# A five-layer transformer pass on one core: order of work in the stage tails and in the attention loops

## The diff under test

Four things. In the tails, the second block goes unit by unit over both column halves (before: all units for one half, then all for the other), and ScalarE and VectorE split one weight unit ahead of the hand-over and gather block 1's first half behind it. In the loops of a0, c, a1, d and x, VectorE makes the lower halves one unit later in its order. In c, both blocks of transposed p share bank 6, which the turned outputs now use too, and the values get bank 7. In c, VectorE scales the outputs of job n behind the softmax of job n + 2.

```diff
# TensorE, close
-                for c in range(2):
-                    for s in left[1]:
+                for s in left[1]:
+                    for c in range(2):
...
# TensorE, turn_p
+                one = st == "c"
                 for kb in range(blocks):
-                    clear(6 + kb)
+                    bk, c0 = (6, 2 * P * kb) if one else (6 + kb, 0)
+                    if kb == 0 or not one:
+                        clear(bk)
...
-                    tr.then_inc(*turned.next((st, "p", n, kb)))
-                    emptied[6 + kb] = [(act_step, (st, "pT", n, kb))]
+                    if kb == blocks - 1 or not one:
+                        tr.then_inc(*turned.next((st, "p", n, kb)))
+                    emptied[bk] = [(act_step, (st, "pT", n, kb))]
# TensorE, mixer_ac: out_turn bank 7 -> 6, values of c bank 6 -> 7
-                            emptied[6] = [(dve_step, (st, "o", n))]
+                            emptied[7] = [(dve_step, (st, "o", n))]
# ScalarE, close (VectorE the same with lo_to)
-                gather(st, 1, 0)
+                last = u0 + total + 3
+                hi_to(last - len(tail) + 1)
                 if st != STAGES[-1]:
                     hand_on(st, 0)
-                last = u0 + total + 3
-                hi_to(last - len(tail) + 1)
+                gather(st, 1, 0)
                 gather(st, 1, 1)
# VectorE, mixer_ac
+                def outputs(n):
+                    e.wait_ge(*pool_step.at((st, "o rsqrt", n)))
+                    for q in range(2):
+                        d = e.scalar_tensor_tensor(a.o[:, n % 2, q * P:(q + 1) * P], half(7)[:, q * P:(q + 1) * P], a.cst[:, n % 2, q:q + 1],
+                                                   a.gn[:, :], op0=ALU.mult, op1=ALU.mult)
+                    d.then_inc(*dve_step.next((st, "o", n)))
...
-                            lo_to(u0 + 4 + n // 2 + 4)
+                            lo_to(u0 + 4 + n // 2 + 3)
...
-                            lo_to(uo + n[0] + 4)
+                            lo_to(uo + n[0] + 3)
...
+                        if n >= 2:
+                            outputs(n - 2)
...
-                            e.wait_ge(*pool_step.at((st, "o rsqrt", n)))
-                            for q in range(2):
-                                d = e.scalar_tensor_tensor(a.o[:, r, q * P:(q + 1) * P], half(6)[:, q * P:(q + 1) * P], s[:, q:q + 1], a.gn[:, :],
-                                                           op0=ALU.mult, op1=ALU.mult)
-                            d.then_inc(*dve_step.next((st, "o", n)))
+                            if n >= 6:
+                                outputs(n)
# VectorE, mixer_d and mixer_x: each lo_to of the loop one unit less, as above
```

More of the change, by code:

```diff
@@ L553, in turn_p @@
                 e.wait_ge(*dve_step.at((st, "p", n)))
+                one = st == "c"
                 for kb in range(blocks):
-                    clear(6 + kb)
+                    bk, c0 = (6, 2 * P * kb) if one else (6 + kb, 0)
+                    if kb == 0 or not one:
+                        clear(bk)
                     for i in range(slots):
-                        tr = e.transpose(half(6 + kb)[:, i * P:(i + 1) * P], soft.p[:, n % 2, i, kb * P:(kb + 1) * P], ident[:, :])
-                    tr.then_inc(*turned.next((st, "p", n, kb)))
-                    emptied[6 + kb] = [(act_step, (st, "pT", n, kb))]
+                        tr = e.transpose(half(bk)[:, c0 + i * P:c0 + (i + 1) * P], soft.p[:, n % 2, i, kb * P:(kb + 1) * P], ident[:, :])
+                    if kb == blocks - 1 or not one:
+                        tr.then_inc(*turned.next((st, "p", n, kb)))
+                    emptied[bk] = [(act_step, (st, "pT", n, kb))]
             def heads_to_rows(st, n, b, values_of):
@@ L580, in out_turn @@
                 def out_turn(n):
-                    turn(a.o[:, n % 2, :], (st, "o", n), (7,), 2, [[(dve_step, (st, "o", n))]])
-                    emptied[7] = [(x_lo_full, ((st, "o", n), 0))]
+                    turn(a.o[:, n % 2, :], (st, "o", n), (6,), 2, [[(dve_step, (st, "o", n))]])
+                    emptied[6] = [(x_lo_full, ((st, "o", n), 0))]
                 def out_ready(s, b):
@@ L614, in mixer_ac @@
                             out_turn(n - 1)
-                        clear(6)
+                        clear(7 if st == "c" else 6)
                         e.wait_ge(*act_step.at((st, "pT", n, b)))
@@ L619, in mixer_ac @@
                                 for kb in range(b + 1):
-                                    mm = e.matmul(half(6)[:, q * P:(q + 1) * P], a.soft.pT[:, n % 2, kb, q, :],
+                                    mm = e.matmul(half(7)[:, q * P:(q + 1) * P], a.soft.pT[:, n % 2, kb, q, :],
                                                   a.v[:, kb, (2 * g + q) * P:(2 * g + q + 1) * P], start=kb == 0, stop=kb == b)
                             mm.then_inc(*psum_full.next((st, "values", n)))
-                            emptied[6] = [(dve_step, (st, "o", n))]
+                            emptied[7] = [(dve_step, (st, "o", n))]
                             if n == 7:
@@ L997, in copy_pT @@
                     dst = at[st].soft.pT[:, n % 2, kb, 0:slots, :]
-                    ps = half(6 + kb)[:, 0:slots * P].rearrange("p (i n) -> p i n", n=P)
-                    e.wait_ge(*turned.at((st, "p", n, kb)))
+                    one = st == "c"
+                    ps = half(6)[:, 2 * P * kb:2 * P * kb + slots * P] if one else half(6 + kb)[:, 0:slots * P]
+                    ps = ps.rearrange("p (i n) -> p i n", n=P)
+                    e.wait_ge(*turned.at((st, "p", n, blocks - 1 if one else kb)))
                     e.activation(reversed_block(dst) if backwards else dst, ps, ACT.Copy).then_inc(*act_step.next((st, "pT", n, kb)))
@@ L1020, in out_turned @@
                     g, b = jobs_gb[n]
-                    turned_hi(a.aT, b, (st, "o", n), 2, 2 * g, (7,))
+                    turned_hi(a.aT, b, (st, "o", n), 2, 2 * g, (6,))
                 for what, n in order_qk:
@@ L1055, in mixer_ac @@
                                     e.wait_ge(*act_step.last())
-                                sq = e.activation(a.square[:, :], half(6)[:, q * P:(q + 1) * P], ACT.Square, accum_out=a.cst[:, n % 2, q:q + 1])
+                                sq = e.activation(a.square[:, :], half(7)[:, q * P:(q + 1) * P], ACT.Square, accum_out=a.cst[:, n % 2, q:q + 1])
                                 sq.then_inc(*act_step.next((st, "squares", n, q)))
@@ L1404, in close @@
                     step()
-                gather(st, 1, 0)
+                last = u0 + total + 3
+                lo_to(last - len(tail) + 1)
                 if st != STAGES[-1]:
                     hand_on(st, 0)
-                last = u0 + total + 3
-                lo_to(last - len(tail) + 1)
+                gather(st, 1, 0)
                 gather(st, 1, 1)
@@ L1493, in out_turned @@
                     g, b = jobs_gb[n]
-                    turned_lo(a.aT, b, (st, "o", n), 2, 2 * g, (7,))
+                    turned_lo(a.aT, b, (st, "o", n), 2, 2 * g, (6,))
+                def outputs(n):
[4 more added lines that the diff above has]
+                    d.then_inc(*dve_step.next((st, "o", n)))
                 for what, n in order_qk:
@@ L1634, in step @@
                         e.tensor_tensor(dst, dst, half(c % 4).rearrange("p (m n) -> p m n", n=S), ALU.mult).then_inc(*dve_step.next((st, "F", c)))
-                    lo_to(u0 + 9 + c)
+                    lo_to(u0 + 8 + c)
                 def rope(b):
@@ L1768, in mixer_x @@
                         if n % 2:
-                            lo_to(u0 + 12 + n // 2)
+                            lo_to(u0 + 11 + n // 2)
                         continue
```

## The computation

```python
# first block, i = 0..3; mixers: a0 = chunk band attention, b = gated linear attention,
# c = differential attention, a1 = chunk band attention; f0..f3 = SwiGLU
h = layer_norm(DN_ALPHA * h + mixer_i(h), ln1_g[i], ln1_b[i])
h = layer_norm(DN_ALPHA * h + swiglu(h, ffn_w_gate_up[i], ffn_w_down[i]), ln2_g[i], ln2_b[i])
# second block: g1, d, x, g2
h = h + 0.5 * rms_norm(swiglu(rms_norm(h)))                 # g1
h = h + rms_norm(merged(rms_norm(h)) @ w_out)               # d: top-k attention and convolution
h = h + rms_norm(cross_attention(rms_norm(h), mem))         # x
h = h + 0.5 * rms_norm(swiglu(rms_norm(h)))                 # g2
# third mixer, c, for each of 8 heads:
p = softmax(q1 k1 + B) - lam * softmax(q2 k2 + B)
o = rms_norm(p @ v, g_norm) * (1 - lambda_init)             # then o @ w_o
```

## Baseline

| | before |
|---|---|
| median of 3 runs | 2002.83 us |
| profiled execution's own time | 1997.7 us |
| its span | 1995.9 us |
| PE busy | 1921.3 us (96%) |
| DVE busy | 1140.9 us (57%) |
| ACT busy | 907.8 us (45%) |
| granted TensorE clock, mean | 0.991 |
| chain that ended last: PE, DVE, ACT | 67%, 6%, 3% |

### Profiler output for the unedited kernel

The page is one execution under the profiler, slowest core; times in us unless marked ns, Lnnn a source line. Parts: engine busy times, 40 slices in busy tenths (PEclk is TensorE's granted clock), DMA queues, the critical chain, the costliest instruction groups (busy, mean ns, idle before and its releaser), DMA issues.

```text
span 1995.9 us, 30674 instructions
## 1 busy us (share of the span) xinstructions
PE 1921.3 (96%) x13026; PEld 1739.2 (87%) x13026; DVE 1140.9 (57%) x1701; ACT 907.8 (45%) x1410; POOL 41.0 (2%) x62
## 2 busy tenths in 40 slices
PE   8999999979999998999999999999998998999998
PEld 5879987769998887998797999899987987889996
DVE  3665446646544667554565654565556857546543
ACT  3644443623443464444364444344445545445442
POOL 0000000000000000000000000000000000000000
PEclk9999999989999999999999999999999999999999
DMA  8636555525555642655573655475547325626651
GB/s 258 222 106 211 187 177 163 177 103 174 185 185 182 218 148 95 213 179 189 171 252 106 192 188 187 132 225 176 188 152 229 121 84 196 232 87 201 190 182 72
DMA packets 245967, 346.19 MB, mean 173 GB/s; under 512 B 9198, under 2 KB 211566, under 8 KB 245831
## 3 DMA queue, kind: packets, MB, share of 16 engines
q1 hardware_dynamic: 244816, 343.52, 52.8%
q10 hardware_dynamic: 918, 0.63, 0.1%
q0 software_dynamic: 96, 0.08, 0.0%
HBM read 343.07 MB, written 1.13 MB: 172 GB/s over the span
## 4 chain that ended last, share of the span: by engine, by line
PE 67%; DVE 6%; ACT 3%; issue 1%; POOL 1%; DMA 0%; DVEq 0%; POOLq 0%; ACTq 0%
PE bank L403 36%; PE bank L420 28%; DVE w_lo L1283 3%; ACT w_hi L893 1%; PE bank L434 1%; PE bank L567 1%; ACT c_p L991 1%; PE bank L602 0%; PE bank L557 0%; PE bank L858 0%; POOL c_stats L1809 0%; PE bank L843 0%; ACT c_square L1056 0%; DMA w_raw<-w_out 0%; DVE c_p L1524 0%
## 5 line engine op out<-in xcount | busy, mean ns | idle before, releaser
L1283 DVE TENSOR_TENSOR w_lo<-w_raw,w_hi 128x1024 fp32r<-128x1024 f32 (+1 forms) x618 | 719.7, 1207 | 603.6 <-ACT w_hi L893 602.4
L893 ACT ACTIVATE w_hi<-w_raw 128x1024 fp32r<-128x1024 f32 (+1 forms) x618 | 611.1, 1040 | 565.0 <-PE bank L403 272.5
L403 PE MATMUL bank<-xT_hi,w_hi 128*128 128x256 f32 x2496 | 712.4, 285 | 2.1 <-ACT b_silu_r L1095 2.1
L403 PE MATMUL bank<-xT_lo,w_hi 128*128 128x256 f32 x2496 | 706.9, 283 | 0.0
L403 PE MATMUL bank<-xT_hi,w_lo 128*128 128x256 f32 x2496 | 706.8, 283 | 0.0
L403 PEld LDWEIGHTS bank<-xT_hi,w_hi 128*128 128x128 f32 x2496 | 479.4, 192 | 12.0 <-issue 6.6
L403 PEld LDWEIGHTS bank<-xT_lo,w_hi 128*128 128x128 f32 x2496 | 479.5, 192 | 0.2
L403 PEld LDWEIGHTS bank<-xT_hi,w_lo 128*128 128x128 f32 x2496 | 479.6, 192 | 0.0
L420 PE MATMUL bank<-w_hi,xT_hi 128*128 128x256 f32 (+2 forms) x656 | 219.7, 335 | 14.0 <-DVE w_lo L1283 7.8
L420 PE MATMUL bank<-w_lo,xT_hi 128*128 128x256 f32 (+2 forms) x656 | 216.1, 329 | 0.0
L420 PE MATMUL bank<-w_hi,xT_lo 128*128 128x256 f32 (+2 forms) x656 | 215.6, 329 | 0.0
(11 more groups left out here) (271 smaller groups left out, 1775.7 us busy)
## 6 DMA issues: line engine op xcount, KB each, us to landing
w_raw<-ffn_w_gate_up SPq DMA_DIRECT2D x88, 1024.0 KB, 5.1
w_raw<-ffn_w SPq DMA_DIRECT2D x66, 1024.0 KB, 5.3
w_raw<-ffn_w_down SPq DMA_DIRECT2D x44, 1024.0 KB, 5.0
w_raw<-a_w_qkv SPq DMA_DIRECT2D x24, 1024.0 KB, 6.1
w_raw<-w_in SPq DMA_DIRECT2D x18, 1024.0 KB, 5.2
w_raw<-b_w_in SPq DMA_DIRECT2D x12, 1024.0 KB, 5.2
w_raw<-c_w_qkv SPq DMA_DIRECT2D x12, 1024.0 KB, 5.3
w_raw<-a_w_o SPq DMA_DIRECT2D x8, 1024.0 KB, 4.9
```

The costliest lines, as they stand in the source:

```text
L403: mm = e.matmul(ps[:, m, :], w[wi][:, t, m * P:(m + 1) * P], x[ai][:, k0 + t, :], start=t == 0 and i == 0, stop=t == tiles - 1 and i == 2)
L893: e.activation(w_hi[u % SPLIT_SLOTS][:, sl], raw[u % RAW_SLOTS][:, sl], ACT.Copy).then_inc(*w_hi_full.next((u, k)))
L1283: e.tensor_tensor(l, raw[u % RAW_SLOTS][:, sl], h.bitcast(F32), ALU.subtract).then_inc(*w_lo_full.next((u, k)))
```

## A guess before measuring

TensorE bounds the kernel and only its waits can be won: 13.5 us gained less 11 us of new waits gives 2000.3 us, set to 1999.5 us for somewhat more gain in c's loop; range 1992 to 2006.5 us.

## Measured

The kernel needs nearly the same time, 0.17% less.

The changed kernel takes 1998.87 us (median of 18 runs, 1994.18 to 2001.93) against 2002.54 us before (18 runs, 1998.57 to 2006.21): a ratio of 0.9983, 95% interval 0.9975 to 0.9990. It is faster, by 0.17%.

What follows compares the result with a forecast made beforehand.

Steps and rivals of the forecast that it cites:

- c's waits at the transposes of p are bank 6, held by the values: In c's loop, TensorE's 5.2 and 2.6 us waits are bank 6 held until VectorE scales the values; about 7 us gained.
- The lag frees VectorE ahead of the logits: Loops of a0, a1, d, x: lower halves one unit later end most of a 2.4 us scores wait; about 3.5 us.
- The tails free a unit earlier: In the tails: 1.5 us of two hand-overs' pre-norm wait, another 1.5 us from short w_lo waits behind FFN stages.
- The unit left over makes a new wait: After the loops, VectorE's leftover lower half delays xT_lo: 2.9 us each in three stages, about 2 in x; 11 us price.

## Review

### Why the prediction was right, and what its sum left out

The forecast was 1999.5 us, a gain of 13.5 us against a price of 11 us; measured were 1998.87 us. The main cause of the small result is that two parts of the change gain and the third takes most of it back: c's new banks alone (values in bank 7, their scaling behind a later softmax) made the kernel 8.0 us faster (ratio to before 0.9960), the new order in the tails, at the stages' ends, alone 6.0 us (0.9970), the lag, by which VectorE makes the weights' lower halves one unit later, alone 5.2 us slower (1.0026), and all together only 0.17% faster. With the lag undone where the output products run, and all else kept, the kernel took 1987.97 us (0.9937). The three parts alone add up to 8.8 us, not to the 3.4 us of the whole: in the traces 2.9 us of waits at c's transposes of p end with the lag alone as well as with the banks, and so are counted twice; what makes up the rest is not shown.

- *c's waits at the transposes of p are bank 6, held by the values; about 7 us.* Right in kind, too large: with c's banks alone 0.9 us of 7.8 us was left. In the traces c's loop (from f1's hand-over to c's own) went from 116.0 to 110.6 us, so 5.4 us rather than 7: 1.4 us came back as a wait for the outputs of the job before the last, which the end of the loop needs at once, and the clock was at 0.57 for 12 us near the loop's end, where the kernel before had 4 us at 0.57.
- *The lag frees VectorE ahead of the logits; about 3.5 us in the loops of a0, a1, d and x.* In the traces 2.5 us. Right in a0: its 2.4 us wait at the scores is gone and its loop is 2.9 us shorter; a1's and x's are 0.9 us shorter together. Wrong in d, which is 1.3 us longer: 1.2 us at the scores went, 1.7 us at the products behind the attention and 0.8 us at the output products came, both waits for a lower half.
- *The tails free a unit earlier; about 3 us.* Too small: the tails alone gave 6.0 us. In the changed kernel's trace the wait for the pre-norm fell by 2.2 us, and the short waits for w_lo, outside the first stage's opening and d, from 3.0 to 0.9 us.
- *The unit left over makes a new wait of 2.9 us in a0, c and a1 and about 2 us in x.* Measured: 3.02 us three times and 1.92 us. Undoing the lag of the output products took them to 0.8 us or less.
So that the time came within 1 us of the forecast is in part luck: terms were off in opposite ways, gains in the tails that it had too small, gains in the loops that it had too large, and a clock that it left out. Outside the four hand-overs the traces show a gain of 14.0 us, near the forecast 13.5 us. The traced executions alone would have said 3.3 us slower (2001.04 against 1997.7 us); the medians of 18 runs each decide.

### What to carry to other kernels

A lag in an in-order program is a debt: whatever the loop puts off is done at the loop's end, so price it there, where the tail may have no gap on that engine. Price a wait of TensorE by its idle time and by the clock behind it. When a releaser named in the waits runs next to another instruction of the same engine, look in the code for which semaphore the waiting line takes before believing the name; at c's transposes of p the softmax was named, p had been complete for 4.3 us, and the bank was what they waited for. The page "Perfetto Trace Analysis" of the Trainium skill, under "Matmuls", has independent groups rotate through different PSUM banks, so that one's evacuation overlaps the next one's products; this case agrees, with 7.8 us of waits down to 0.9 us by the banks and the placing of the evacuation.
